# Storing each head's relative-bias line once, reversed, and reading it backwards

## The edit

Each head's line is stored once: `bias_line` has 32 x 384 values, 48 KB. Place i of a line now stands for the distance 127 - i, so the line is reversed. One store at the start writes all 32 lines (the place of the first store before); the second store and the wait for it are gone. A tile is read with a row step of one: row p begins at place p of its line. In such a tile the distances fall from left to right, so VectorE reads the 128 or 256 columns backwards, with a step of minus one. The masks move to the mirrored columns and keep their sizes.

```diff
@@ bucket_one_hot
-    rel = np.arange(LINE) - 256
+    rel = 127 - np.arange(LINE)
@@ build
-        bias_line = nc.dram_tensor("bias_line", [NH_DIFF * 2 + NH_SWA, P, LINE], F, kind="Internal").ap()
+        bias_line = nc.dram_tensor("bias_line", [NH_DIFF * 2 + NH_SWA, LINE], F, kind="Internal").ap()
...
-        line_out = [sem("line_out_diff"), sem("line_out_swa")]
+        line_out = sem("line_out")
@@ gpsimd
-                if k == NH_DIFF:
-                    pool.wait_ge(line_out[1], 16)
-                src = bass.AP(bias_line.tensor, bias_line.offset + 2 * k * P * LINE + P,
-                              [[LINE - 1, P], [P * LINE, 2], [1, 2 * P]])
+                src = bass.AP(bias_line.tensor, bias_line.offset + 2 * k * LINE, [[1, P], [LINE, 2], [1, 2 * P]])
...
                 if k >= NH_DIFF:
-                    link(nc.gpsimd.memset(b[:, :, 0:HD], MASKED))
-                    link(nc.gpsimd.memset(b[HD:P, :, HD:2 * HD], MASKED))
-                nc.gpsimd.memset(b[0:HD, :, 3 * HD:4 * HD], MASKED).then_inc(bt_ready, 1)
+                    link(nc.gpsimd.memset(b[:, :, 3 * HD:4 * HD], MASKED))
+                    link(nc.gpsimd.memset(b[HD:P, :, 2 * HD:3 * HD], MASKED))
+                nc.gpsimd.memset(b[0:HD, :, 0:HD], MASKED).then_inc(bt_ready, 1)
...
                 if s == item_slot(0) - 1:
-                    pool.wait_ge(line_out[0], 16)
+                    pool.wait_ge(line_out, 16)
@@ scalar
-            def line_store(branch):
-                heads = slice(branch * NH_SWA, (branch + 1) * NH_SWA)
-                act.dma_start(bias_line[heads], pT[heads, 0, 1, :].unsqueeze(1).to_broadcast([NH_SWA, P, LINE])
-                              ).then_inc(line_out[branch], 16)
-
-            line_store(0)
+            act.dma_start(bias_line, pT[0:NBUCKET, 0, 1, :]).then_inc(line_out, 16)
...
-                if s == item_slot(4):
-                    line_store(1)
@@ vector
                         last = nc.vector.tensor_tensor_reduce(
-                            out=e[:, b, m, c0:c1], in0=S[m][:, c0:c1], in1=bt[:, k % 3, m, 2 * P - (c1 - c0):],
+                            out=e[:, b, m, c0:c1], in0=S[m][:, c0:c1], in1=bt[:, k % 3, m, c1 - c0 - 1::-1],
                             scale=1.0, scalar=-3e38, op0=ALU.add, op1=ALU.max, accum_out=rmax[:, b, m, t:t + 1])
```

## The computation

```python
rel = kpos[None, :] - qpos[:, None]
bias = bias_table[t5_bucket(rel)].astype(jnp.float32)
...
s = jnp.einsum('bqhmd,bkhmd->bhmqk', q_blk, k).astype(jnp.float32) * ATTN_SCALE + bias
s = jnp.where(allowed, s, -jnp.inf)
p = jax.nn.softmax(s, axis=-1)
...
mix = g[:, :, 0] * ya + g[:, :, 1] * yb
x = x + jnp.einsum('bsd,de->bse', mix, w_out[l])
x = x + moe_ffn(rms_norm(x, ffn_norm_g[l]), ...)
```

## The kernel as it stood

| | |
|---|---|
| median of 3 runs | 1326.03 us (1323.68 to 1326.69) |
| span of the profiled execution, first to last instruction | 1321.8 us |
| own time of that execution | not listed apart; the median is 4.2 us above the span |
| busy, share of the span | PE 85%, PEld 41%, ACT 18%, DVE 26%, POOL 6% |
| DMA | 448.38 MB, mean 339 GB/s |
| first store | issued at 10.04 us, lands after 40.1 us |
| second store | issued at 113.64 us, lands after 35.9 us |

### Profiler output for the unedited kernel

One profiled execution on the slowest core, in us unless ns is written; L12 is line 12 of the kernel. 1 busy time (PEld: TensorE's weight loads), 2 busy tenths in 40 slices (PEclk: granted clock), 3 DMA queues, 4 the chain that ended last, 5 costly groups with the idle time before them and its releaser, 6 DMA issues.

```text
span 1321.8 us, 13839 instructions
## 1 busy us (share of the span) xinstructions
PE 1119.8 (85%) x5183; PEld 546.7 (41%) x5183; DVE 346.6 (26%) x783; ACT 239.6 (18%) x501; POOL 73.3 (6%) x129
## 2 busy tenths in 40 slices
PE   5889499789998988888889897979787888888888
PEld 4667388673342423232324242423232323232323
DVE  3587354632111111111111111111111111212121
ACT  4467366510110000000000000000000101010100
POOL 3323230000000000000000000000000000000000
PEclk8999799789999999999999899999999989898999
DMA  9956734487999999999999999999999999999996
GB/s 267 268 185 184 198 106 160 169 317 269 373 387 387 387 387 387 387 387 387 387 387 387 387 387 387 387 387 387 387 387 387 387 387 387 387 387 387 387 387 240
DMA packets 222921, 448.38 MB, mean 339 GB/s; under 512 B 4544, under 2 KB 9712, under 8 KB 222800
## 3 DMA queue, kind: packets, MB, share of 16 engines
q1 hardware_dynamic: 216480, 436.23, 90.1%
q10 hardware_dynamic: 4736, 6.43, 3.1%
q0 software_dynamic: 1680, 5.39, 1.4%
HBM read 440.69 MB, written 7.34 MB: 339 GB/s over the span
## 4 chain that ended last, share of the span: by engine, by line
DMA 40%; PE 40%; SPq 12%; ACT 2%; DVE 2%; issue 2%; POOL 0%; DVEq 0%; POOLq 0%; ACTq 0%
DMA ring<-in_expert_w_gate_up 34%; PE bank L1277 25%; PE bank L1083 13%; SPq L357 12%; DMA ring<-in_w_in 3%; DMA bias_line<-pT 3%; PE bank L1088 1%; ACT e L625 1%; DMA bt<-bias_line 0%; PE bank L1296 0%; ACT r_qb L727 0%; DVE gates L903 0%; ACT ring_r L558 0%; DVE e L841 0%; ACT r_k L713 0%
## 5 line engine op out<-in xcount | busy, mean ns | idle before, releaser
L1277 PE MATMUL bank<-ring,r_k 128*64 128x512 f32 x3040 | 710.4, 621 | 132.9 <-DMA ring<-in_expert_w_gate_up 118.1
L1277 PEld LDWEIGHTS bank<-ring,r_k 128*64 128x64 f32 x3040 | 248.1, 142 | 554.5 <-issue 553.5
L1032 DVE TENSOR_SCALAR gates<-bank 128x256 f32<-128x256 f32 x64 | 27.2, 425 | 642.8 <-PE bank L1277 642.8
L706 ACT ACTIVATE gates<-gates 128x256 f32<-128x256 f32 x64 | 26.7, 416 | 615.4 <-DVE gates L1032 615.4
L1083 PE MATMUL bank<-ring_r,xres_r 128*128 128x512 f32 (+1 forms) x416 | 107.4, 402 | 4.2 <-ACT ring_r L558 3.9
L1026 DVE TENSOR_TENSOR xres<-xres,bank 128x512 f32<-128x512 f32 x66 | 43.8, 684 | 165.3 <-PE bank L1083 165.3
L1083 PEld LDWEIGHTS bank<-ring_r,xres_r 128*128 128x128 f32 x416 | 77.5, 196 | 20.1 <-issue 4.1
L1083 PE MATMUL bank<-r_qb,pT 128*128 128x512 f32 x128 | 63.5, 618 | 11.1 <-ACT r_qb L727 11.1
L774 DVE TENSOR_TENSOR ring_r<-ring,ring_r 128x2048 fp32r<-128x2048 f32 (+1 forms) x30 | 66.2, 2214 | 16.1 <-ACT ring_r L558 16.1
L727 ACT ACTIVATE r_qb<-bank 128x512 f32<-128x512 f32 x32 | 19.1, 597 | 264.4 <-PE bank L1277 264.4
L1083 PE MATMUL bank<-pT,yb 128*128 128x128 f32 x544 | 65.3, 280 | 1.0 <-DVE pT L986 1.0
(11 more groups left out here) (178 smaller groups left out, 589.8 us busy)
## 6 DMA issues: line engine op xcount, KB each, us to landing
ring<-in_expert_w_gate_up SPq DMA_DIRECT2D x126, 2048.0 KB, 19.5
ring<-in_expert_w_down SPq DMA_DIRECT2D x64, 2048.0 KB, 19.5
ring<-in_w_in SPq DMA_DIRECT2D x12, 2048.0 KB, 14.1
bias_line<-pT ACTq DMA_DIRECT2D x2, 3072.0 KB, 38.0
bt<-bias_line POOLq DMA_DIRECT2D x16, 256.0 KB, 3.6
ring<-in_w_out SPq DMA_DIRECT2D x2, 2048.0 KB, 9.5
xres<-in_x SPq DMA_DIRECT2D x4, 512.0 KB, 3.9
ring<-in_w_in SPq DMA_DIRECT2D x1, 1024.0 KB, 5.1
```

Source lines behind the costliest of these rows:

```text
L706: nc.scalar.activation(sigm[:, n % 2, :], gate_c[:, n % 2, :], ACT.Sigmoid, scale=ALPHA).then_inc(sigm_ready, 1)
L1032: nc.vector.tensor_scalar(gate_c[:, n % 2, :], src[:, 0], LIMIT, None, ALU.min).then_inc(gate_ready, 1)
L1277: last = nc.tensor.matmul(ps[half, :], lhsT[:, kk, half], chunk_rows(m + a, kk, first), start=kk == 0 and not bias_is_in, stop=kk == KB - 1)
```

## A guess before measuring

Expert weight streaming by DMA bounds the kernel from 290 us on, the order of work before it. Savings of 8.0 + 16.1 = 24.1 us leave a 1297.7 us span, plus 4.2 us: 1301.9 us, range 1299.7 to 1304.4 us.

## On the chip

The edit saved 1.6% of the run time.

The changed kernel takes 1303.57 us, the median of four runs (1303.25 to 1304.37); the kernel before, beside it, 1324.86 us (1322.38 to 1326.69). The ratio is 0.984 [0.983, 0.986]. The profiled execution of the changed kernel took 1304.37 us with a span of 1302.6 us.

What follows compares the result with a forecast made beforehand.

Steps and rivals of the forecast that it cites:

- The bound and the pass-through: Expert weights stream for 1031.8 us at 378 GB/s; time saved before 214 us starts that stream earlier by as much.
- Rival (e): The stores go, but the expert weight stream swallows the gain: 1326 us, chance 0.02.
- Part one: First store shrinks from 3 MB to 48 KB; ScalarE's early waits for w_in chunks go: 8.0 us, bounds 6.7 and 8.5.
- Rival (b): Only the second store mattered, the w_in chunks being late by themselves: 1309.9 us, chance 0.04.
- the 1.3 us for chunk 0: Saving taken from ScalarE's first wait, 1.8 us for the first w_in chunk; bounds 0 and 1.8 us.
- Part two: Second store and GpSimd's wait for it go; item 7's transpose comes 14.9 us earlier: 16.1 us in all, bounds 14.9 and 16.9.
- The clock behind the gap: TensorE products and transposes after item 7's gap run faster: 1.2 us taken of 2.0 us.
- Part three: Tiles read with row step one, rows 4 bytes apart, still land in 3.6 us: no change in time.
- Rival (c): Tiles land late from 3 KB of memory; gain gone at 8.7 us: chance 0.04 between 6.5 and 8.7 us, 0.05 beyond.
- Part four: VectorE's scores read the tile backwards at the same pace: cost nothing, upper bound 13.5 us for 16 items.
- rival (a): VectorE's backward read is slow: 1308.7 us, or 1315.4 us if all of it shows; chance 0.08.
- What lies around the span: Time outside the profiled span, taken as 4.2 us: median of the runs, 1326.0 us, above the span of 1321.8 us.

Runs made afterwards that it cites:

- a spare store: Changed kernel plus a 3 MB store into a spare tensor at the old first store's place, nobody waiting for it early: 1308.54 us, ratio 0.988.
- The spare store without that wait: Changed kernel plus a 3 MB store into a spare tensor in item 4's slot, the old second store's place, no tile waiting: 1314.66 us, ratio 0.993.

## Afterwards

### Why the prediction was right, and where it wasn't

**The bound and the pass-through: right.** From the first product with expert weights to the end it is 1026.2 to 1026.4 us in both traces of both kernels, and what is saved ahead of it shows in the span. Rival (e) is out. The 55 pieces of the earlier trace rows were the longest of 92; no DMA piece is among the others either. Unit 25 to the end is even 1.1 us shorter, which no step had: the starts of the router's 32 products lie between 261.6 and 265.1 us, 3.5 us, where they lay between 280.0 and 284.8 us.

**Part one: right in the mechanism, one term wrong.** The two certain waits and the clock behind them were 6.7 and up to 0.9 us; unit 0 to 4 gave 7.5 and 7.0 us, and a spare store took them back. Rival (b) is out. The failed step is the 1.3 us for chunk 0, "since chunk 0 was far along when the store began". It gave -2.3 and -0.7 us. Chunk 0 lands anywhere within 3 us whatever the store does, and I had one trace of it, with a wait of 1.8 us, from which no gain should have been taken. The landing of chunk 1 was placed too early as well, at 16 to 22 us after the start; it landed at 28.4 us in the trace after, past the 27 us that I had named as a sign of being wrong. ScalarE didn't ask before 28.87 us, as the late chunk 0 had moved it. Where chunk 0 came early, chunk 1 was indeed waited for 0.35 to 0.96 us. The rate was about as counted, 259 GB/s from the start to 28.4 us (227 GB/s from 15 to 20 us), but that makes 7.4 MB, not five: chunks 2 and 3 and GpSimd's loads were under way too, and chunk 2 landed only 5.4 us behind chunk 1. So chunk 1's wait went by a margin of 0.5 us, in a trace whose late chunk 0 helped it.

**Part two: the turn right, its cause half right, the clock term too large.** Item 7's turn was to be 14.9 us earlier, with some 3 us of gap left: it was 15.0 and 15.5 us, and 3.26 us. The prediction put 5.89 us down to GpSimd's wait for the store itself. The spare store without that wait cost 12.3 of the 15.0 us, so the wait was worth 2.7 us and the traffic the rest: with the wait gone, tile 8 itself is late, after 9.2 us. The clock behind the gap was to give 1.2 us more and gave 0.5 and 0.3 us (unit 16 to 25), as the gap that stayed still drops it: in the changed kernel unit 16's first eight products took 2.69 us, where unit 15's took 2.07 us, and the granted clock was 0.73 from 144 to 150 us, 1.00 from 135 to 141.

**Part three: right, though one of its signs was set too low.** Tiles land in 3.8 to 4.1 us at the median in the changed kernel and its variants. The slowest took 18.7 and 18.0 us in the two traces of the kernel before, beside the old store, and 7.0 and 6.8 us in those of the changed one. The prediction called itself wrong if a tile landed later than 6.5 us. Two did in each trace of the changed kernel, after 6.6 to 7.0 us; but apart from the slowest one, two tiles had taken 6.8 to 7.6 us in each trace of the kernel before as well, and VectorE's scores waited for none after the change. Rival (c) is out.

**Part four: right.** The backward read costs nothing that a trace can show, and rival (a) falls. The rule on pairs of words from an 8-byte boundary, named in the prediction (the Trainium skill, Vector Engine (DVE) Microarchitecture Reference, 5.2 Measured stream behaviour on trn2), would have made an item 0.54 us longer, by the estimate worked out there, if a descending pair did not count. The scores took 356 ns at the median both ways: the descending read keeps the pace of the forward one.

**The sum.** Predicted 24.1 us of span, measured 19.2 and 24.0 us in two pairs; the difference between the pairs is chunk 0's landing (1.6 us) and units 4 to 11 (3.4 us). In the latter the products behind the gap of item 0's transpose run at a clock that differs from run to run: unit 7's 24 took 7.94, 7.08 and, with GpSimd's loads held back, 5.50 us, after the same gap of 3.35 us; from 70 to 78 us the granted clock was 0.65, 0.83 and 1.00. By medians the kernel gained 21.3 and 22.6 us.

**What lies around the span: wrong.** I took 4.2 us, the median of the runs less the span of the one profiled execution. The profiled executions with their own times show 1.7 us (1325.4 and 1323.7) and 1.8 us (1304.37 and 1302.6). The other 2.5 us were spread between runs: at 1.7 us the span of 1321.8 us belongs to an execution of about 1323.5 us, of a kernel whose runs go from 1322.0 to 1329.5 us. With 1.7 us the sum would have been 1299.4 us, lower than both medians, 1301.3 and 1303.6 us, and the bounds 1297.2 to 1301.9 us, with the first measured median outside. So this error covered for the terms that fell short, chunk 0 and the clock behind the gap above all, and that the forecast came within 1.7 us is in part luck.

### What to carry to other kernels

A store that writes the same row many times was paid for here by what landed beside it: 6 MB of replicated rows became 48 KB, read with overlapping rows, and what had cost the most was not the wait for the store but the late tile load and the late weight chunks beside it. Before pricing a wait for such a transfer, ask what comes late next while it is still under way. A wait seen once, at the first load of a kernel, has a spread of its own; take no gain from it until two traces show the same.

### What was unexpected

Reading an operand backwards (step of minus one) cost VectorE nothing here: 279, 356 and 421 ns against 280, 356 and 421. Loads of 256 rows of 1 KB that start 4 bytes apart landed about as fast as rows 1532 bytes apart: 4.0 us against 3.6 and 4.3 us in the two traces of the kernel before. The first chunk's landing varies by 3 us between traces, by 1 us between two of the same kernel, and the same TensorE gap of 3.35 us is followed by 24 products of anything from 5.50 to 7.94 us; what decides either was not found.
